# A decoder trunk on eight cores: output tiles taken in turn with the merge's last column group

## The edit

The last five items (dc = 7) and the 17 tiles make one list, `tail`, that all engines follow: two items, three tiles, an item, three tiles, an item, five tiles, an item, six tiles. There PSUM is four pairs of banks, given out in turn; an item takes two pairs, a tile one. The results xn have ten buffers in place of six, four of them outside the rows of onT that the merge still reads; the residual x has five in place of seven, whose first loads are issued before the tail.

```diff
     scr = sb.alloc("scr", [128, D], F32)
     fst = [sb.alloc(f"fst{i}", [128, 6], F32) for i in range(4)]
+    xn = [sb.alloc(f"xn{i}", [128, D], F32) for i in range(2)]
...
-    xt = [xtp[i] for i in (6, 4, 5, 0, 1, 2, 3)]
+    xt = [xtp[i] for i in (6, 4, 5, 0, 1)]
...
+    xn += [sb.alloc(f"xn{i}", [128, D], F32) for i in range(4, 10)]
+    NXT = 5
+    NXN = 10
...
+    k7 = items.index((7, 0))
+    tail = [("item", k7), ("item", k7 + 1)] + [("tile", t) for t in (0, 1, 2)]
+    tail += [("item", k7 + 2)] + [("tile", t) for t in (3, 4, 5)]
+    tail += [("item", k7 + 3)] + [("tile", t) for t in range(6, 11)]
+    tail += [("item", k7 + 4)] + [("tile", t) for t in range(11, ntile)]
...
+    def xn_of(ti):
+        return ti % 4 if ti < 11 else ti - 7
...
+        for kind, n in tail:
+            if kind == "item":
+                pool_item(e, n)
+            elif n < ntile - 2:
+                x = xn[xn_of(n)]
+                e.wait_ge(norm_act.s, norm_act.at(n, "x"))
+                e.tensor_tensor(x[:], x[:], lnb[:], op=ALU.add).then_inc(y_pool.s, y_pool.up(n))
...
+    def pe_tail(e):
...
+        pairs = [3, first, (first + 1) % 3, (first + 2) % 3]
+        turn = 0
+        for kind, n in tail:
+            if kind == "item":
+                banks = [2 * pairs[(turn + q // 2) % 4] + q % 2 for q in range(4)]
+                turn += 2
+                pe_last_item(e, n, banks, readers)
+            else:
+                banks = [2 * pairs[turn % 4] + q for q in range(2)]
+                turn += 1
+                pe_tile(e, n, banks, readers)
...
+    def pe_tile(e, ti, banks, readers):
+        if ti == 0:
+            e.wait_ge(ld_wo.s, ld_wo.at())
+        r0 = ti * 128
+        m = min(128, TT - r0)
+        e.wait_ge(mt_pool.s, mt_pool.at(items.index((7, (r0 + m - 1) // 413 if m == 128 else 4))))
+        for j in banks:
+            pe_bank_free(e, readers, j)
+            readers[j] = (z_dve, (ti,))
...
+    def act_tail(e):
+        due = None
+        for kind, n in tail:
+            if kind == "item":
+                act_item(e, n, 0)
+                if due is not None:
+                    act_normal(e, due)
+                due = None
+                act_item(e, n, 1)
+            else:
+                act_spread(e, n)
+                if due is not None:
+                    act_normal(e, due)
+                due = n if n < ntile - 2 else None
...
+        if 4 <= ti < 11:
+            e.wait_ge(st_y[ti % 4].s, st_y[ti % 4].at(ti - 4))
```

More of the change, by code:

```diff
@@ L120, in build_program @@
     EbL = sb.alloc("EbL", [128, 2, 3, 4], F32)
+    sraw_at = sb.cur
     sraw = [[sb.alloc(f"sraw{x}{i}", [128, (96, 80)[x]], F32) for i in range(2)] for x in range(2)]
@@ L183, in build_program @@
     assert sb.cur <= region6
+    sb.cur = region6
+    xn.append(sb.alloc("xn2", [128, D], F32))
+    sb.cur = sraw_at
+    xn.append(sb.alloc("xn3", [128, D], F32))
+    assert sb.cur <= region
     sb.cur = (nc.sbuf_base + 63) // 64 * 64 + 8 * (X0 + TT) * 2 + 16 * TT * 2
     xtp = [sb.alloc(f"xtp{i}", [128, D], F32) for i in range(7)]
-    xt = [xtp[i] for i in (6, 4, 5, 0, 1, 2, 3)]
+    xt = [xtp[i] for i in (6, 4, 5, 0, 1)]
     sb.cur = (nc.sbuf_base + 63) // 64 * 64 + 8 * (X0 + TT) * 2
-    xn = [sb.alloc(f"xn{i}", [128, D], F32) for i in range(6)]
-    NXT = 7
-    NXN = 6
+    xn += [sb.alloc(f"xn{i}", [128, D], F32) for i in range(4, 10)]
+    NXT = 5
+    NXN = 10
     SLOT = [[0, 1, 2, 3, 4, 5, 6], [7, 8, 9, 10, 0, 1, 2], [3, 4, 5, 6, 7, 8, 9], [0, 1, 2, 3, 4, 5, 6]]
@@ L316, in sp_program @@
                 e.wait_ge(ln_dve.s, ln_dve.at(ti, "y"))
-            e.dma_start(out=y_d[r0:r0 + m, :], in_=xn[ti % NXN][0:m, :]).then_inc(
-                st_y[ti % NXN].s, st_y[ti % NXN].up(ti, by=16))
+            e.dma_start(out=y_d[r0:r0 + m, :], in_=xn[xn_of(ti)][0:m, :]).then_inc(
+                st_y[xn_of(ti)].s, st_y[xn_of(ti)].up(ti, by=16))
         for j in range(NXN):
-            e.wait_ge(st_y[j].s, st_y[j].at(ntile - 1 - (ntile - 1 - j) % NXN))
+            last = max(ti for ti in range(ntile) if xn_of(ti) == j)
+            e.wait_ge(st_y[j].s, st_y[j].at(last))
     def sp_transpose(e, i, h):
@@ L344, in sp_x @@
             e.wait_ge(f1_done.s, f1_done.at(last_of[5], 3))
-        elif j < 5:
+        else:
             e.wait_ge(f1_done.s, f1_done.at(last_of[6], 3))
-        else:
-            e.wait_ge(f1_done.s, f1_done.at(last_of[7], 3))
         e.dma_start(out=xt[j][0:m, :], in_=xtok_d[r0:r0 + m, :]).then_inc(ld_xt[j].s, ld_xt[j].up(ti, by=16))
@@ L444, in pool_program @@
             pool_conv(e, steps[15], h)
-        for k, (dc, b) in enumerate(items):
-            t0, n = tb[b], tb[b + 1] - tb[b]
+        for k, (dc, b) in enumerate(items[:k7]):
             if k == 1:
@@ L459, in pool_program @@
                 pool_copy(e, 15, 0)
-            e.wait_ge(mrg_dve.s, mrg_dve.at(k, 1))
-            e.tensor_tensor(mT[:, dc, t0:t0 + n], m1[k % 2][:, 0:n], thb[k % 2][:, 0:n], op=ALU.add).then_inc(
-                mt_pool.s, mt_pool.up(k))
+            pool_item(e, k)
             if k in last_of and items[k][0] < 5:
@@ L472, in pool_program, with pool_item @@
         e.wait_ge(ld_lnb.s, ld_lnb.at())
[L473 to L476, removed]
+        for kind, n in tail:
[5 more added lines that the diff above has]
+                e.tensor_tensor(x[:], x[:], lnb[:], op=ALU.add).then_inc(y_pool.s, y_pool.up(n))
+    def pool_item(e, k):
+        dc, b = items[k]
+        t0, n = tb[b], tb[b + 1] - tb[b]
+        e.wait_ge(mrg_dve.s, mrg_dve.at(k, 1))
+        e.tensor_tensor(mT[:, dc, t0:t0 + n], m1[k % 2][:, 0:n], thb[k % 2][:, 0:n], op=ALU.add).then_inc(
+            mt_pool.s, mt_pool.up(k))
     def pool_x(e, b):
@@ L563, in pe_program @@
         pe_merge(e)
-        pe_final(e)
+        pe_tail(e)
     def pe_step(e, st, p):
@@ L921, in pe_merge @@
                     pe_sample_ssq(e, 3, 1)
-    def pe_final(e):
-        e.wait_ge(ld_wo.s, ld_wo.at())
+    def pe_tail(e):
         n0 = len(ring)
[L926 to L942, removed]
+        readers = [ring[max(n for n in range(n0) if n % RING == j)] for j in range(RING)] + [None, None]
+        first = (n0 % RING + 1) // 2 % 3
+        pairs = [3, first, (first + 1) % 3, (first + 2) % 3]
[9 more added lines that the diff above has]
+                pe_tile(e, n, banks, readers)
@@ new lines, in pe_bank_free, with pe_last_item @@
+    def pe_bank_free(e, readers, j):
+        if readers[j] is not None:
+            before, before_tag = readers[j]
+            e.wait_ge(before.s, before.at(*before_tag))
+    def pe_last_item(e, k, banks, readers):
+        dc, b = items[k]
+        t0, n = tb[b], tb[b + 1] - tb[b]
+        if b == 0:
+            e.wait_ge(ld_fw[dc % 3].s, ld_fw[dc % 3].at(dc))
+        for q in range(4):
+            pe_bank_free(e, readers, banks[q])
+            readers[banks[q]] = (th_act, (k, q)) if q < 2 else (mrg_dve, (k, q - 2))
+            bank = PS[:, banks[q], :]
+            bank_of["mg", k, q] = bank
+            for c in range(8):
+                rhs = xT[:, c, X0 + t0:X0 + t0 + n] if q < 2 else onT[:, c + (8 if q == 3 else 0), t0:t0 + n]
+                w0 = (q % 2) * 1024 + c * 128
+                mm = e.matmul(bank[:, 0:n], lhsT=wu[:, 2 * (dc % 3) + q // 2, w0:w0 + 128], rhs=rhs,
+                              start=(c == 0), stop=(c == 7))
+            mm.then_inc(f1_done.s, f1_done.up(k, q))
@@ new lines, in pe_tile @@
+    def pe_tile(e, ti, banks, readers):
[7 more added lines that the diff above has]
+            readers[j] = (z_dve, (ti,))
+        bank_of["o", ti] = PS[0:m, banks[0]:banks[0] + 2, :]
+        for hh in range(2):
+            for c in range(8):
+                mm = e.matmul(PS[0:m, banks[hh], :], lhsT=mT[:, c, r0:r0 + m],
+                              rhs=wo[:, c, hh * 512:(hh + 1) * 512], start=(c == 0), stop=(c == 7))
+        mm.then_inc(f2_done.s, f2_done.up(ti))
@@ L952, in act_program @@
         act_merge(e)
-        act_final(e)
+        act_tail(e)
     def act_step(e, st, p):
@@ L1143, in act_merge @@
         e.wait_ge(qe_pool.s, qe_pool.at(15, 1))
-        for k, (dc, b) in enumerate(items):
-            n = tb[b + 1] - tb[b]
+        for k in range(k7):
             if k == 2:
@@ L1151, in act_merge @@
             for q in range(2):
[L1152 to L1158, removed]
+                act_item(e, k, q)
                 if k == 0 and q == 1:
@@ L1174, in act_merge, with act_item @@
                     act_sample_rstd(e, 3, x)
[L1176 to L1180, removed]
+    def act_item(e, k, q):
+        b = items[k][1]
+        n = tb[b + 1] - tb[b]
+        e.wait_ge(f1_done.s, f1_done.at(k, q))
+        if q == 0 and k >= 2:
+            e.wait_ge(mrg_dve.s, mrg_dve.at(k - 2, 0))
+        elif q == 1 and k >= 2:
+            e.wait_ge(mt_pool.s, mt_pool.at(k - 2))
+        e.activation(out=(tha, thb)[q][k % 2][:, 0:n], in_=bank_of["mg", k, q][:, 0:n], func=AF.Tanh,
```

(61 more changed lines are left out.)

## The program it belongs to

```python
h = jnp.einsum('btd,de->bte', x, w_in)          # projections of both branches, gates mg_a and mg_b
...
p_a = jnp.einsum('btv,vd->btd', o_a, w_br_gla)
p_b = jnp.einsum('btv,vd->btd', o_b, w_br_hgrn)
merged = jax.nn.sigmoid(mg_a) * p_a + jax.nn.sigmoid(mg_b) * p_b
y = jnp.einsum('btd,de->bte', merged, w_out)
z = (DEEPNORM_ALPHA * x + y).astype(f32)
mu = jnp.mean(z, axis=-1, keepdims=True)
zc = z - mu
var = jnp.mean(zc * zc, axis=-1, keepdims=True)
out = zc * lax.rsqrt(var + NORM_EPS) * ln_g + ln_b
```

## Baseline

| | us |
|---|---|
| median of 3 runs | 850.43 (849.95 to 850.66) |
| the profiled execution, its own time | 851.51 |
| its span on the slowest core (core 1) | 849.6 |
| spans of the eight cores | 844.0 to 849.6 |
| PE busy | 795.0 (94%) |
| DVE busy | 482.5 (57%) |
| ACT busy | 429.9 (51%) |
| POOL busy | 419.3 (49%) |

### Profiler output for the unedited kernel

One profiled execution on the slowest core, in us unless ns is written; L12 is line 12 of the kernel. 1 busy time (PEld: TensorE's weight loads), 2 busy tenths in 40 slices (PEclk: granted clock), 3 DMA queues, 4 the chain that ended last, 5 costly groups with the idle time before them and its releaser, 6 DMA issues.

```text
span 849.6 us, 18293 instructions; the slowest of 8 cores (844.0 to 849.6 us)
## 1 busy us (share of the span) xinstructions
PE 795.0 (94%) x5716; PEld 474.9 (56%) x5716; DVE 482.5 (57%) x916; ACT 429.9 (51%) x734; POOL 419.3 (49%) x430
## 2 busy tenths in 40 slices
PE   3888999999999999999999999989999999999991
PEld 0546656657566657656657656645555555554440
DVE  2445667667577667677767677632221122214998
ACT  1546567567577567567557567343111111114674
POOL 5233676583776683766673666561211221111554
PEclk9999999999999999999999999999999999999996
DMA  8937475534544534435721235852517221011773
GB/s 116 161 71 118 59 159 113 134 80 107 106 125 113 130 83 106 113 95 114 165 71 58 89 94 112 158 159 76 100 19 131 50 50 51 1 51 50 246 231 149
DMA packets 52860, 89.49 MB, mean 105 GB/s; under 512 B 30192, under 2 KB 35328, under 8 KB 51616
## 3 DMA queue, kind: packets, MB, share of 16 engines
q1 hardware_dynamic: 41872, 58.88, 24.5%
q0 software_dynamic: 10896, 29.45, 21.8%
HBM read 85.18 MB, written 26.28 MB: 131 GB/s over the span
## 4 chain that ended last, share of the span: by engine, by line
PE 80%; DVE 5%; issue 5%; ACT 4%; DMA 4%; POOL 1%; DVEq 0%; ACTq 0%; SPq 0%; POOLq 0%
PE PS L705 31%; PE PS L878 25%; PE PS L718 11%; PE PS L940 2%; DMA wu<-wp 2%; DVE xtp L1465 2%; PE PS L770 2%; PE PS L773 1%; PE PS L731 1%; ACT scr L1189 1%; PE PS L806 1%; DVE vbf L1334 1%; DMA S<-s 1%; ACT xn L1202 1%; PE PS L808 1%
## 5 line engine op out<-in xcount | busy, mean ns | idle before, releaser
L705 PE MATMUL PS<-xT,wu 128*128 128x512 bf16 x944 | 221.3, 381 | 4.4 <-DMA wu<-wp 3.2
L705 PEld LDWEIGHTS PS<-xT,wu 128*128 128x128 bf16 x944 | 89.0, 98 | 96.5 <-issue 7.4
L461 POOL TENSOR_TENSOR mT<-m,thb 128x413 bf16<-128x413 f32 (+1 forms) x40 | 42.2, 1056 | 161.2 <-DVE thb L1432 161.2
L878 PE MATMUL PS<-xT,wu 128*128 128x413 bf16 (+1 forms) x640 | 118.9, 338 | 0.6 <-DVE so L1396 0.6
L878 PE MATMUL PS<-onT,wu 128*128 128x413 bf16 (+1 forms) x640 | 118.8, 338 | 0.0
L533 POOL CAST S0b<-S 128x1024 bf16<-128x1024 f32 x32 | 42.1, 1315 | 126.0 <-DVE S L1388 66.1
L1426 DVE SCALAR_TENSOR_TENSOR m<-tha,PS 128x413 f32<-128x413 bf16 (+1 forms) x40 | 23.4, 585 | 135.8 <-PE PS L878 130.8
L718 PE MATMUL PS<-wu,xT 128*128 128x256 bf16 x768 | 89.4, 272 | 6.1 <-DVE vbf L1334 3.7
L878 PEld LDWEIGHTS PS<-xT,wu 128*128 128x128 bf16 x640 | 62.2, 98 | 49.8 <-issue 0.8
L878 PEld LDWEIGHTS PS<-onT,wu 128*128 128x128 bf16 x640 | 62.2, 98 | 48.8
L1157 ACT ACTIVATE tha<-PS 128x413 bf16<-128x413 f32 (+1 forms) x40 | 20.7, 517 | 134.6 <-PE PS L878 134.5
(11 more groups left out here) (157 smaller groups left out, 1273.4 us busy)
## 6 DMA issues: line engine op xcount, KB each, us to landing
S<-s SPq DMA_DIRECT2D x32, 512.0 KB, 6.3
s<-S SPq DMA_DIRECT2D x32, 512.0 KB, 4.0
wu<-wp POOLq DMA_DIRECT2D x20, 512.0 KB, 9.8
wu<-fw POOLq DMA_DIRECT2D x8, 1024.0 KB, 9.7
xtp<-xtok SPq DMA_DIRECT2D x16, 512.0 KB, 5.1
y<-xn SPq DMA_DIRECT2D x16, 512.0 KB, 3.6
onT<-wp POOLq DMA_DIRECT2D x7, 512.0 KB, 14.7
xT<-xb POOLq DMA_DIRECT2D x3, 1024.0 KB, 13.4
```

What stands on the lines that cost most here:

```text
L461: e.tensor_tensor(mT[:, dc, t0:t0 + n], m1[k % 2][:, 0:n], thb[k % 2][:, 0:n], op=ALU.add).then_inc(mt_pool.s, mt_pool.up(k))
L705: mm = e.matmul(bank[:], lhsT=wslot(st.p, piece)[:, col:col + 128], rhs=xT[:, c, X0 + st.t0:X0 + st.t0 + BLK], start=(c == 0), stop=(c == 7))
L878: mm = e.matmul(bank[:, 0:n], lhsT=wu[:, 2 * (dc % 3) + q // 2, w0:w0 + 128], rhs=rhs, start=(c == 0), stop=(c == 7))
```

## Forecast, written ahead of the run

VectorE, not TensorE, was taken to pace the kernel's end. Last z at 834.2 (833.5 by TensorE) instead of 840.0 gives 5 us back, 4.4 net after fewer x buffers: 846.0 us, range 843.3 to 849.3.

## Timing with the edit

The kernel needs nearly the same time, 0.37% less.

| | before | after |
|---|---|---|
| median, us | 850.78 (20 runs) | 848.12 (20 runs) |
| ratio, with its 95% interval | | 0.9963 (0.9956 to 0.997) |
| the profiled execution's own time, us | 851.51 | 850.13 |
| its span on the slowest core, us | 849.6 (core 1) | 848.2 (core 5) |
| mean span of its eight cores, us | 846.0 | 843.3 |

The ratio amounts to 3.1 us; two of the 20 executions before and three after were in the chip's slower state, and it is taken from the others. "Tail" is from M to the end of the span.

A forecast was written before the change was run, and what follows sets the result against it.

The forecast's parts named there:

- VectorE sets the pace, because the product with gamma is stretched under GpSimd's addition of beta: Kernel's end before the change: z every 4.04 us against TensorE's 3.46; gamma product grows from 1.3 to 3.3 us.
- The first eleven tiles fit in the gaps: Tiles among the last merge items: tile 0 ready at 757.5 rather than 775.4; VectorE, given pauses, keeps up.
- At the last item the engines' order makes mT late, at 816, 3.5 us after TensorE wants it, and VectorE is free for tile 11 at 814: Last merge item: ScalarE serves tile 10 first, GpSimd adds beta before the merge, so TensorE gets mT late for tile 12.
- six more of them, as forecast: Interleaved tail: switching between Tanh and Ln costs six more table loads, 1.28 us each.
- From there the last z comes at 834.2 by VectorE or 833.5 by TensorE, the five last tiles at TensorE's 3.46 us: Last six tiles: 814 + 5 x 4.04 by VectorE, 816 + 5 x 3.46 by TensorE, against 840.0 before.
- Some is lost to fewer x buffers: Five x buffers, refilled behind GpSimd's add, lose some of the 5 us; 4.4 us net taken.
- writing 5: Gain at the last z, from 840.0 before to 834.2 or 833.5, taken as 5 us coming back.

## Afterwards

### Why the prediction was right, and where its sum was not

The forecast was 846.0 us; 848.1 came, 3.1 us faster than before where 4.4 were forecast.

In what follows z is VectorE's first step on an output tile, and mT is the sum that GpSimd writes for each merge item and that the tiles' matmuls read.

The main cause of the outcome: VectorE, which sets the pace of the output tiles, now starts them 18 us sooner, in gaps of the merge. At tile 11 it is 6.7 us ahead; that is as much as TensorE's own pace allows (z at 66.2 us after the first VectorE product of the last column group, where the kernel before reached 66.3 once VectorE no longer slowed it). Of these 6.7 us, 5.3 are given back at the last merge item. There mT comes late, TensorE idles 4.07 us and then runs tile 12 in good part at half clock, so the last z is only 1.4 us sooner. With that item one tile sooner in the list the idle time was 0.6 us, the clock stayed full, and the kernel took 843.43 us, 0.9906 of before (0.9889 to 0.9924) instead of 0.9963.

- *VectorE sets the pace, because the product with gamma is stretched under GpSimd's addition of beta.* Right. With that addition cut to 8 of 1024 columns in the kernel before, every product took 1.27 to 1.29 us instead of up to 3.3, tiles came 3.46 us apart and the kernel took 0.9885 of its time. The Trainium skill, "SBUF — State Buffer", section "Who interferes with whom", says that a VectorE instruction with two SBUF inputs contends with a GpSimd one that reads SBUF, that the ports they share are an exclusive lock, and that the order of issue decides which of the two blocks. The trace agrees: before, the addition ran from 783.77 to 786.13 and the product that started at 783.94 ended at 787.21, 1.1 us behind it, where it takes 1.28 alone; z, with one of its two inputs in PSUM, took 1.2 us in the changed kernel with the addition over it or without.
- *The first eleven tiles fit in the gaps.* Right: z of tile 0 came 10.3 us and z of tile 11 66.2 us after the first product of the last column group, 28.2 and 72.9 before.
- *At the last item the engines' order makes mT late, at 816, 3.5 us after TensorE wants it, and VectorE is free for tile 11 at 814.* Right and nearly exact, on a core whose merge ran 0.7 us later than the one that the forecast was read from: mT was complete at 816.6, the wait 4.07 us, z of tile 11 at 814.12. The cause is two orders: with both tanh ahead of the waiting scaling, and the item's sum ahead of the waiting addition of beta, the wait fell to 1.9 us and the kernel to 0.992 of before. As the timeline reads, the rest is ScalarE finishing the squares of one tile and the scaling of another and loading a table; no run took these away. The Trainium skill, "ScalarE activation tables: per-element evaluation and per-set limits", section "What a function is on this engine", puts two functions of different sets 1283 ns apart; the loads here took 1.28 us, and there are six more of them, as forecast.
- *From there the last z comes at 834.2 by VectorE or 833.5 by TensorE, the five last tiles at TensorE's 3.46 us.* This is the step that failed, in two ways. First, the two engines' sums were set side by side as alternatives, and they are one behind the other: tile 12 waits for TensorE, and the four tiles behind it then go at VectorE's 4.1 us, not 3.46. With the clock kept up by spare matmuls the last z came 16.4 us behind that of tile 12, not 13.8, and at 89.1 after the same first product, where the forecast amounts to 87.0. Second, the clock was left out: after 4.07 us of idle time the granted clock was 0.50, and z of tile 12 came 6.5 us after the start of its matmuls (5.1 to 6.5 over the eight cores), against 3.8 with the clock up. Filling the idle time brought the tail from 98.9 to 100.3 us (mean 99.6) down to 97.4 on all cores: 1.5 to 2.9 us, mean 2.3. The Trainium skill, "TensorE: Matmul & The Clock Gate", section "What's actually happening", names 1.2 GHz as the state of an idle engine, released by activity; the trace of the slowest core agrees, with 0.50 while tile 12 starts and 1.00 again from 823; on two of the eight cores the clock was still at 1.00 when TensorE went on, and fell about 1 us later.
- *Some is lost to fewer x buffers.* Not seen. With the pairs of banks and all buffers of the change, but items before tiles, the time was 0.9996 of before (0.9986 to 1.0006) and the spacing of the tiles unchanged; and in the changed kernel every wait of VectorE ahead of a z is put down to TensorE, none to a load of x.
- One gain that the sum did not hold makes up for part of the miss. What follows the last z took 8.2 us instead of 9.6, because the last product with gamma lay under less of GpSimd's addition, 1.94 us instead of 3.2. That such a difference reaches the end is shown: with the addition cut in tile 14 alone, the kernel before took 0.9979 of its time. The four pairs of banks are no such gain. With items before tiles they free tile 0 from a wait of 0.9 us and shorten the tail by 1.1 us in the trace, too little for the times to confirm; but the forecast had tile 0 start without a wait.

In sum, on the same scale the last z was forecast 5.8 us sooner (92.8 to 87.0, or 840.0 less 834.2), and 1.4 came. Of the difference 2.3 us went to the clock and 2.1 to the two paces in a row. Against it stand the 1.4 us by which the forecast went from 5.8 down to 4.4 (0.8 by writing 5, and 0.6 for the x buffers, which cost nothing), and the 1.4 us at the end. That these two offset most of the miss is luck. The tail is 2.8 us shorter, beside 3.1 us in the times.

### What to carry to other kernels

When two stages are interleaved, cost the last handover from the first to the second by itself: list, engine by engine, what stands in each in-order queue ahead of the work that the critical engine will wait for, and leave that engine as much other work as the handover takes. Here moving one item by one tile raised the gain over the kernel before from 0.37% to 0.94%. Behind a gap, add the slower engine's pace to the end of the gap rather than compare two separate sums, and look at the granted clock after it.

### What the runs showed of the hardware that was not expected

- After TensorE had been idle 4.0 to 4.1 us in a dense stream, its granted clock was at 0.50 on all eight cores, on six of them by the time it went on and on two only about 1 us after. z of tile 12 was late by 1.5 to 2.9 us, differing from core to core with the same program: on core 4 TensorE worked 2.8 us at 0.50 and z was 1.5 us late, on core 5 it worked 5.5 us at 0.50 and z was 2.9 us late, about half in each case. After 1.9 us or 0.6 us of idle time the clock stayed at 1.00 on all eight.
- VectorE and GpSimd fall into a pattern of two tiles: the product with gamma takes 3.27 us in one and 1.94 in the next, because one addition of beta starts just before the product (828.37 and 828.53 on core 5 of the changed kernel: 3.28 us) and the next is already under way when the product comes (831.83 and 833.34: 1.93 us). Where the pattern stands at the last tile is worth 1.3 us at the end of the kernel.
